# All 64 first down tiles in two-part form, their sums between the operations of the best-sixteen chain

**Profile.** How to read it: one execution, slowest core, us unless ns; L and a number is a source line. 1 busy time by engine, 2 the same in 40 slices (tenths; PEclk the granted TensorE clock), 3 DMA queues, 4 the chain that set the end, 5 groups by cost and what they waited for, 6 DMA issues and landing times.

```text
span 1331.9 us, 25692 instructions
## 1 busy us (share of the span) xinstructions
PE 1317.9 (99%) x8196; PEld 1136.5 (85%) x8196; DVE 770.9 (58%) x1681; ACT 706.0 (53%) x1138; POOL 1054.9 (79%) x466
## 2 busy tenths in 40 slices
PE   9999999999999999999999999999999999999997
PEld 9798888888788887899998888888888888888886
DVE  5765644446426534289992588888787777311113
ACT  7355555556365455345564444444555555565564
POOL 7665788887897876968888877777887777888885
PEclk9999999999999999999999999999999999999999
DMA  8554687774757544745555555555555555665652
GB/s 310 195 181 168 222 313 283 284 268 133 243 198 273 194 155 144 262 136 189 186 177 187 178 172 173 173 165 168 176 185 173 174 173 177 233 205 190 196 195 96
DMA packets 73132, 263.19 MB, mean 198 GB/s; under 512 B 8224, under 2 KB 9120, under 8 KB 72704
## 3 DMA queue, kind: packets, MB, share of 16 engines
q1 hardware_dynamic: 73088, 262.63, 58.2%
HBM read 259.98 MB, written 2.62 MB: 197 GB/s over the span
## 4 chain that ended last, share of the span: by engine, by line
PE 91%; DVE 3%; POOL 2%; issue 2%; ACT 1%; DMA 1%; POOLq 0%; DVEq 0%; ACTq 0%
PE bank L1047 16%; PE bank L1072 15%; PE bank L1074 15%; PE bank L1073 15%; PE bank L1048 8%; PE bank L1024 4%; PE bank L1026 4%; PE bank L1025 4%; PE bank L1596 2%; PE bank L1051 2%; POOL wlo L477 2%; PE bank L1050 1%; PE bank L1216 1%; DMA raw<-stream 1%; PE bank L1578 1%
## 5 line engine op out<-in xcount | busy, mean ns | idle before, releaser
L477 POOL TENSOR_TENSOR wlo<-raw,whi 128x1024 fp32r<-128x1024 f32 x432 | 1039.9, 2419 | 247.8 <-ACT whi L555 246.3
L555 ACT ACTIVATE whi<-raw 128x1024 fp32r<-128x1024 f32 x432 | 455.1, 1057 | 291.1 <-PE bank L1074 224.9
L1047 PE MATMUL bank<-xhl,whi 128*128 128x512 f32 x959 | 346.0, 400 | 0.8 <-POOL wlo L477 0.4
L1072 PE MATMUL bank<-whi,xhl 128*128 128x512 f32 x792 | 312.6, 395 | 1.3 <-POOL wlo L477 0.8
L1074 PE MATMUL bank<-whi,xhl 128*128 128x512 f32 x792 | 308.7, 390 | 0.0
L1073 PE MATMUL bank<-wlo,xhl 128*128 128x512 f32 x792 | 308.3, 389 | 0.0
L1048 PE MATMUL bank<-xhl,wlo 128*128 128x256 f32 x959 | 269.0, 281 | 0.0
L1047 PEld LDWEIGHTS bank<-xhl,whi 128*128 128x128 f32 x959 | 180.4, 188 | 41.4 <-issue 1.5
L1048 PEld LDWEIGHTS bank<-xhl,wlo 128*128 128x128 f32 x959 | 181.2, 189 | 5.1 <-issue 0.2
L1072 PEld LDWEIGHTS bank<-whi,xhl 128*128 128x128 f32 x792 | 148.7, 188 | 34.0 <-POOL wlo L477 1.5
L1074 PEld LDWEIGHTS bank<-whi,xhl 128*128 128x128 f32 x792 | 148.7, 188 | 31.6
(11 more groups left out here) (337 smaller groups left out, 1530.6 us busy)
## 6 DMA issues: line engine op xcount, KB each, us to landing
raw<-stream SPq DMA_DIRECT2D x432, 512.0 KB, 3.3
arena<-ada SPq DMA_DIRECT2D x48, 512.0 KB, 4.9
arena<-rows SPq DMA_DIRECT2D x5, 512.0 KB, 7.1
xs<-x SPq DMA_DIRECT2D x2, 512.0 KB, 5.1
arena<-rows SPq DMA_DIRECT2D x1, 1024.0 KB, 7.0
x_spill<-xs SPq DMA_DIRECT2D x1, 1024.0 KB, 6.4
xs<-x_spill SPq DMA_DIRECT2D x1, 1024.0 KB, 5.3
arena<-hgmask SPq DMA_DIRECT2D x1, 512.0 KB, 6.7
```

The source lines that it names most:

```text
L477: nc.gpsimd.tensor_tensor(wlo[:, slot, :], raw[:, slot, :], whi[:, slot, :].bitcast(F32), ALU.subtract).then_inc(lo_done, 1)
L555: nc.scalar.activation(whi[:, slot, :], raw[:, slot, :], ACT.Copy).then_inc(hi_done, 1)
L1047: nc.tensor.matmul(dst, h_, xhl[:, k, :, :], start=(k == 0), stop=False)
L1072: nc.tensor.matmul(bank[b][:, :], ah[:, ts], whi[:, slot, cs], start=start, stop=False)
```

**Timings so far.**

| | before |
|---|---|
| time of the profiled execution, us | 1333.71 |
| its span, us | 1331.9 |
| TensorE busy | 1317.9 us, 99% |
| VectorE busy | 770.9 us, 58% |
| ScalarE busy | 706.0 us, 53% |
| GpSimd busy | 1054.9 us, 79% |
| mean granted TensorE clock | 0.998 |
| share of TensorE in the chain of waits that ended last | 91% |

**Task.**

```python
def peer(h, w_q, keys1, keys2, expert_down, expert_up):
    q = jnp.einsum('btd,dq->btq', h, w_q).reshape(B, T, H, 2, PEER_DQ // 2)
    s1 = jnp.einsum('bthc,kc->bthk', q[..., 0, :], keys1)
    s2 = jnp.einsum('bthc,kc->bthk', q[..., 1, :], keys2)
    v1, i1 = lax.top_k(s1, K)          # K = 16 of 128 keys, 8 heads, 256 tokens
    v2, i2 = lax.top_k(s2, K)
    cand = (v1[..., :, None] + v2[..., None, :]).reshape(B, T, H, K * K)
    cidx = (i1[..., :, None] * PEER_NKEYS + i2[..., None, :]).reshape(B, T, H, K * K)
    top_s, pos = lax.top_k(cand, K)
    idx = jnp.take_along_axis(cidx, pos, axis=-1)
    g = jax.nn.softmax(top_s, axis=-1)
    ...
        a = jax.nn.gelu(jnp.einsum('pd,ped->pe', xx, expert_down[ii]), approximate=False)
        return jnp.einsum('pe,ped->pd', gg * a, expert_up[ii])
```

**Change tried.** All 64 first down tiles take the two-part form. Their sums are placed by a count at build time: after each operation of the chain an estimate of its length is added, and whenever 2.08 have been gathered one sum is emitted (the count begins at -2.5). The two reductions of 128 x 6400 are in four parts each. The transposes of the chosen experts now follow tile 58 in place of tile 56. In f_tile and f_tile_wide the matmuls with the high part of the weights come first and wait only for that; those with the low part follow behind a second wait.

```diff
-SUMMED_AT = 44
+CHOSEN_AT = 58
...
             def expert_units(c, i):
...
-                if c < SUMMED_AT:
-                    act.wait_ge(tile_used, k + (T_PEER + c + 1))
-                else:
-                    act.wait_ge(S("expert_sum"), k + (c - SUMMED_AT + 1))
+                act.wait_ge(S("expert_sum"), k + (c + 1))
...
-                src = bank[(4 if c < SUMMED_AT else 1) + c % 2][:, 0:T]
+                src = bank[1 + c % 2][:, 0:T]
...
-            EXP_AT = 40
+            EXP_AT = 44
...
             def f_tile(slot, count, dst, turned=None, ks=range(KC)):
-                pe.wait_ge(lo_done, count)
+                pe.wait_ge(hi_done, count)
                 for k in ks:
...
                     nc.tensor.matmul(dst, h_, xh[:, k, :], start=(k == 0), stop=False)
                     nc.tensor.matmul(dst, h_, xl[:, k, :], start=False, stop=False)
-                    last = nc.tensor.matmul(dst, l_, xh[:, k, :], start=False, stop=(k == KC - 1))
+                pe.wait_ge(lo_done, count)
+                for k in ks:
+                    last = nc.tensor.matmul(dst, split_of(slot, k)[1], xh[:, k, :], start=False, stop=(k == KC - 1))
...
+            def f_tile_wide(slot, count, dst):
+
+                pe.wait_ge(hi_done, count)
+                for k in range(KC - 1):
+                    nc.tensor.matmul(dst, split_of(slot, k)[0], xhl[:, k, :, :], start=(k == 0), stop=False)
                 pe.wait_ge(lo_done, count)
+                for k in range(KC):
+                    nc.tensor.matmul(dst[:, 0:T], split_of(slot, k)[1], xh[:, k, :], start=False, stop=False)
+                nc.tensor.matmul(dst, split_of(slot, KC - 1)[0], xhl[:, KC - 1, :, :], start=False, stop=True)\
+                    .then_inc(tile_used, 1)
...
             def expert_f(c, i):
...
-                f_tile(c % R, k + (T_PEER + c + 1), bank[4 + c % 2][:, 0:T])
+                f_tile_wide(c % R, k + (T_PEER + c + 1), bank[4 + c % 2][:, :])
...
+            def summed(c, i):
+                k = 0 if i is None else i * R
+                v.wait_ge(tile_used, k + (T_PEER + c + 1))
+                if c >= 2:
+                    v.wait_ge(S("expert_act"), k + (c - 1))
+                both_ = bank[4 + c % 2][:, :].rearrange("p (a t) -> p t a", a=2)
+                nc.vector.tensor_reduce(bank[1 + c % 2][:, 0:T], both_, AX.X, ALU.add).then_inc(S("expert_sum"), 1)
+
+            spent, sums_made = [-2.5], [0]
+
+            def between(us):
+
+                spent[0] += us
+                if spent[0] >= 2.08:
+                    spent[0] -= 2.08
+                    summed(sums_made[0], None)
+                    sums_made[0] += 1
+
+            def best16(vals, work, top_v, top_i, lists, us):
                 for n in lists:
                     own(nc.vector.max(top_v[:, n, 0:8], vals[:, n, :]))
+                    between(us - 0.01)
...
-            best16(scs, scr, pv, pI, range(32))
+            best16(scs, scr, pv, pI, range(32), 0.2)
...
+                    between(0.8)
...
-            best16(cand, cand2, tv, tp, range(16))
+            best16(cand, cand2, tv, tp, range(16), 0.13)
             own(nc.vector.tensor_copy(tpf, tp.bitcast(U32)))
             ttt(tg, tv, tv[:, :, 0:1].to_broadcast([P, 16, 16]), ALU.subtract).then_inc(S("top_shift"), 1)
...
+            between(2.5)
...
-                own(nc.vector.tensor_reduce(tid[:, ls, :].rearrange("p a b -> p (a b)"), eqs, AX.X, ALU.add))
+                    at = slice(8 * tt + l, 8 * tt + l + 2)
+                    own(nc.vector.tensor_reduce(tid[:, at, :].rearrange("p a b -> p (a b)"), eqs[:, 16 * l:16 * l + 32, :],
+                                                AX.X, ALU.add))
+                    between(1.73)
...
             own(tsc(tiu.bitcast(U32), tiu.bitcast(U32), 127, None, ALU.bitwise_and)); own.sync()
+            between(2.08)
             own(nc.vector.tensor_copy(t1f, tp.bitcast(U32)))
             own(nc.vector.tensor_copy(t2f, tiu.bitcast(U32)))
+            between(2.08)
...
-            for c in range(SUMMED_AT, SUMMED_AT + R):
+            for c in range(sums_made[0], CHOSEN_AT):
                 summed(c, None)
```

More of the change, by code:

```diff
@@ L953, in _ @@
             nc.scalar.activation(tg, tg, ACT.Exp).then_inc(S("top_exp"), 1)
-            for c in range(EXP_AT, SUMMED_AT):
-                expert_units(c, None)
-            with act.Fori(0, (HALF - SUMMED_AT) // R) as i:
+            with act.Fori(0, (HALF - EXP_AT) // R) as i:
                 for u in range(R):
-                    expert_units(SUMMED_AT + u, i)
+                    expert_units(EXP_AT + u, i)
             act.wait_ge(S("weighted"), 2)
@@ L1015, in _, with split_of @@
         def _(pe):
+            def split_of(slot, k):
+                return whi[:, slot, k * P:(k + 1) * P], wlo[:, slot, k * P:(k + 1) * P]
             def f_tile(slot, count, dst, turned=None, ks=range(KC)):
-                pe.wait_ge(lo_done, count)
+                pe.wait_ge(hi_done, count)
                 for k in ks:
@@ L1022, in f_tile @@
                         pe.wait_ge(S("turned_lo"), turn(turned, 4, k // 2 + 1))
-                    h_, l_ = whi[:, slot, k * P:(k + 1) * P], wlo[:, slot, k * P:(k + 1) * P]
+                    h_, _ = split_of(slot, k)
                     nc.tensor.matmul(dst, h_, xh[:, k, :], start=(k == 0), stop=False)
                     nc.tensor.matmul(dst, h_, xl[:, k, :], start=False, stop=False)
-                    last = nc.tensor.matmul(dst, l_, xh[:, k, :], start=False, stop=(k == KC - 1))
+                pe.wait_ge(lo_done, count)
+                for k in ks:
+                    last = nc.tensor.matmul(dst, split_of(slot, k)[1], xh[:, k, :], start=False, stop=(k == KC - 1))
                 if KC - 1 in ks:
@@ L1036, in first_two @@
                             between(n - base)
-            def f_tile_wide(slot, count, dst, turned=None, ks=range(KC)):
+            def f_tile_wide(slot, count, dst):
+                pe.wait_ge(hi_done, count)
+                for k in range(KC - 1):
+                    nc.tensor.matmul(dst, split_of(slot, k)[0], xhl[:, k, :, :], start=(k == 0), stop=False)
                 pe.wait_ge(lo_done, count)
[L1042 to L1051, removed]
+                for k in range(KC):
+                    nc.tensor.matmul(dst[:, 0:T], split_of(slot, k)[1], xh[:, k, :], start=False, stop=False)
+                nc.tensor.matmul(dst, split_of(slot, KC - 1)[0], xhl[:, KC - 1, :, :], start=False, stop=True)\
+                    .then_inc(tile_used, 1)
@@ L1053, in two_wide @@
             def two_wide(base, at, turned):
-                for k in range(0, KC, 2):
+                for pair in range(KC // 2):
+                    pe.wait_ge(S("turned_lo"), turn(turned, 4, pair + 1))
                     for n in range(2):
-                        f_tile_wide((base + n) % R, base + n + 1, bank[at + n][:, :], turned, range(k, k + 2))
+                        slot, dst = (base + n) % R, bank[at + n][:, :]
+                        pe.wait_ge(lo_done, base + n + 1)
+                        (h0, l0), (h1, l1) = split_of(slot, 2 * pair), split_of(slot, 2 * pair + 1)
+                        nc.tensor.matmul(dst, h0, xhl[:, 2 * pair, :, :], start=(pair == 0), stop=False)
+                        nc.tensor.matmul(dst[:, 0:T], l0, xh[:, 2 * pair, :], start=False, stop=False)
+                        nc.tensor.matmul(dst[:, 0:T], l1, xh[:, 2 * pair + 1, :], start=False, stop=False)
+                        last = nc.tensor.matmul(dst, h1, xhl[:, 2 * pair + 1, :, :], start=False,
+                                                stop=(pair == KC // 2 - 1))
+                        if pair == KC // 2 - 1:
+                            last.then_inc(tile_used, 1)
@@ L1601, in _ @@
                 expert_f(c, None)
-            with pe.Fori(0, SUMMED_AT // R - 1) as i:
+            with pe.Fori(0, CHOSEN_AT // R - 1) as i:
                 for u in range(R):
                     expert_f(R + u, i)
[L1606 to L1615, removed]
+            for c in range(CHOSEN_AT - CHOSEN_AT % R, CHOSEN_AT):
+                expert_f(c, None)
             pe.wait_ge(S("chosen"), 1)
@@ L1622, in _ @@
             last.then_inc(S("chosen_T"), 1)
-            with pe.Fori(0, (HALF - CHOSEN_AT) // R) as i:
-                for u in range(R):
-                    expert_f_wide(CHOSEN_AT + u, i)
+            for c in range(CHOSEN_AT, HALF):
+                expert_f(c, None)
             def weights16(j, i):
@@ L1633, in _ @@
             for u in range(R):
-                expert_f_wide(HALF + u, None)
+                expert_f(HALF + u, None)
             with pe.Fori(0, HALF // R - 1) as i:
@@ L1637, in _ @@
                 for u in range(R, 2 * R):
-                    expert_f_wide(HALF + u, i)
+                    expert_f(HALF + u, i)
             def expert_m(c, i, per=R, **kw):
@@ L2278, in _ @@
             LOWEST = -3.0e38
```

(31 more changed lines are left out.)

**Effect.** Run time went up by 0.7%.

The changed kernel took 1343.45 us, the median of 6 runs (1341.12 to 1346.15), beside 1333.91 us (1333.33 to 1334.16) for the kernel before: a ratio of 1.007, with a 95% interval of 1.0059 to 1.008. It is slower by 9.5 us. The profiled execution took 1341.12 us, with a span of 1339.3 us.

What follows compares the result with a forecast made beforehand. TensorE was taken to bound the kernel, VectorE's added sums fitting in total. Gains of 3 us (2.6 and 0.5) against losses of 5 left it about 2 us longer: 1335.6 us, between 1330.5 and 1340.5 us.

Steps and rivals of the forecast that it cites:

- gains of 3 us: On TensorE: 2.6 us from turning 44 three-part tiles into two-part ones, 0.5 us more from starting tiles on high parts.
- losses of 5: TensorE's time lost to late VectorE: some 2.6 us at the first sum, about 1.5 us at each of two later places.
- VectorE would be late in three places only: In the chain: late only at the first sum, the subtraction with copies around it, and the integer operations at the end.
- Two-part tiles gain 0.06 us each: First down tiles: gelus 2.82 us apart for two-part tiles, 2.88 for three-part; 44 tiles turned over save 2.6 us.
- Starting a tile on its high parts gives 0.5 us: Tiles on TensorE: starting on high parts before low parts are there gives 0.5 us more, TensorE being 99% busy.
- A sum can be about 1.5 us late, hardly at all under a table load: Two buffers: sum and gelu must fit the next tile's 2.82 us; hardly any lateness where a 1.28 us load precedes the gelu.
- The first sum costs 2.6 us: Third tile: first sum follows 25 of 32 maxima, its gelu done at 586.8 us, tile could start at about 584.2.
- The subtraction and the integer operations at the end cost about 1.5 us each: Chain on VectorE: the 2.62 us subtraction with copies counts as 2.5 us, takes over 4; end integer operations alike.
- The operations divided in four no longer hinder: Chain on VectorE: the operations divided in four no longer make sums late; no loss counted for them.

**Why the prediction was wrong.**

Forecast were 1335.6 us and a range of 1330.5 to 1340.5 us; measured were 1343.45 us, beside 1333.91 us before. The direction was right, the size was not: gains of 3 us were set against losses of 5 (the three losses named, of 2.6, 1.5 and 1.5 us, add up to 5.6), and against the kernel with all late sums but one cured the losses were 14.2 us. The step that failed is that VectorE would be late in three places only. The waits in those three cost 5.7 us, as was forecast; six waits elsewhere cost 5.4 us more, and restarts and tiles behind table loads came on top.

**The main cause of the loss** is that VectorE came late to single sums, and TensorE, which has only two buffers for its tiles, waited for the gelus behind them: nine waits, 11.1 us in all in the profiled run, where the kernel before has none. Most of that lateness is not VectorE's own work. In these runs an operation of VectorE that reads two SBUF tiles, or copies, casts or scales from SBUF to SBUF, did not run beside GpSimd's subtraction of 2.4 us, which makes the low part of every weight tile; it stood until that was over. A scaling of 16 elements took 2.33 us instead of 0.18, and ended at 749.58 us, where GpSimd's subtraction ended at 749.54. With an operand of each such operation of the chain in PSUM, and every sum where it was, the kernel took 1333.28 us, 10.2 us less, and six of the nine waits (7.4 us) were gone. That the operations are not long by themselves was seen with all sums moved up, their count begun at 0 in place of -2.5: additions of 128 x 32 that fell into gaps of GpSimd took 0.18 us with both operands in SBUF, and those of 128 x 256 that met it 2.56 us; in the changed kernel it was 1.20 and 0.42 us.

The page "SBUF — State Buffer" of the Trainium skill, section "Who interferes with whom", states this (DVE is VectorE): "A DVE instruction with at most one SBUF input, outside the 2-port perf modes, does not contend with GpSimd", while one with two SBUF inputs, beside a GpSimd instruction that reads SBUF, or a copy, cast or scaling in such a mode, does, and whichever comes second waits until the first is through. The traces agree: while GpSimd worked, an addition with an operand in PSUM took 0.18 us, and the same addition from SBUF 1.20 us on average.

The steps, one by one:

- *Two-part tiles gain 0.06 us each.* The size came out by luck. A three-part tile took 2.88 us, and the new order of matmuls brought a two-part tile from 2.82 to 2.79 us, so 0.09 us each were to be had. But in the changed kernel's loops with their table loads one tile in four took 2.92 us, and four took 11.30 us in place of 11.52, which is 0.06 us each.
- *Starting a tile on its high parts gives 0.5 us.* Too small: with only the new order of matmuls put into the kernel before, it took 1329.8 us beside 1334.06 us, 4.3 us less. The 0.03 us for each of its 84 two-part tiles are 2.5 us of that.
- *A sum can be about 1.5 us late, hardly at all under a table load.* The mechanism was right: eight of the nine waits are for a gelu that comes late behind a late sum. Under a load there was no room at all: ten more tiles took about 0.13 us longer behind a load, though the sum ahead of that load was in time. With the loads taken out of the loops the kernel took 1334.95 us, though seven waits, 6.2 us, stayed.
- *The first sum costs 2.6 us.* The wait was 2.56 us. With the count of the sums begun at 0 it was gone, and the kernel took 1335.78 us.
- *The subtraction and the integer operations at the end cost about 1.5 us each.* They cost 1.64 and 1.51 us in the profiled run. This too is in part luck: the subtraction took 2.61 us because it met GpSimd again; in the runs without table loads and with the sums moved up it took 0.41 us.
- *VectorE is late in three places only.* This is the step that failed. The chain's other operations were taken to be as long as in the trace before, or as counted at build time. In that trace the last scaling took 0.43 us, from 699.54 us on, in a gap of GpSimd from 698.00 to 699.84 us; in the changed kernel it took 2.57 us, and with the short scaling before it, and a table load of 1.28 us ahead of the gelu, it cost 1.53 us of TensorE's time. The candidate additions were counted as 0.8 us each at build time; they took between 0.2 and 2.4 us, and cost 1.29, 1.07 and 0.39 us at three tiles. The trace before already gave the hint: six additions of one shape, 128 x 32, had a mean of 0.94 us, beside 0.22 us for twice as many elements.

```profile
L2307 DVE TENSOR_TENSOR arena<-arena 128x32 f32<-128x32 f32 x6 | 5.3, 935 | 0.0
...
L2307 DVE TENSOR_TENSOR arena<-arena 128x64 f32<-128x64 f32 x2 | 0.4, 224 | 0.0
```

- *The operations divided in four no longer hinder.* Not quite: behind one of them, of 1.82 us, a sum came late, a table load followed, and that cost 0.96 us.
- *The losses are 5 us.* In the profiled run the first 64 down tiles took 194.9 us, and 180.7 us in the kernel without loads in the loops, with the sums moved up and with operands in PSUM. So 14.2 us were lost: 10.2 us of waits for gelus (11.1 less the 0.9 that stay), some 2.2 us at eight restarts more, and most of the rest in the tiles behind table loads. A restart costs about 0.27 us beyond the wait itself: the third tile ended 5.63 us after the second, which is the usual 2.79, the wait of 2.56 and 0.28.

What stays open: the median lies 2.3 us above the profiled run. Its first down tile began at 576.73 us, while four kernels with the same program up to there began at 577.5 to 578.7 us in their profiled runs; so an early start, which had nothing to do with the sums, can be some 1 to 2 us of it. The mean granted clock of the six runs is 0.998 in the fastest (1341.12 us) and 0.996 in the slowest (1346.15 us), but only the fastest left a trace.

**What to carry to other kernels.**

Before putting short operations into a chain on VectorE, look at each form's durations one by one: where the same shape takes now 0.2 and now 2.4 us while GpSimd works, the length is a wait, and no count at build time can place anything by it; an operand in PSUM took the wait away here. With two buffers, each single delay counts and not the total: 58 sums fitted easily into the 164 us of their tiles, and still cost some 14 us, until nearly all of them came in time. Several cures of one lateness do not add up: no loads in the loops, sums moved up and operands in PSUM gained 8.5, 7.7 and 10.2 us alone, and 16.0 together.

**What the runs showed of the hardware.**

In these kernels the table load inside a loop came back in every pass where the function before the loop needed another table: 17 loads of 1.28 us from 570 to 765 us, and 3 when a gelu of one column stood ahead of each loop. The kernel before has 12, because four gelus stand between the exponential and its second loop, which has none in it; the change took these away, and so brought five loads more.

A wait of TensorE can cost more than its length. In the profiled run with the operands in PSUM the granted clock fell after the wait of 2.55 us for the first gelu. The stretches of that run (us, PE busy, PEld, DVE, ACT, POOL, then the granted clock, DMA share and GB/s):

```profile
577.00:583.00 6.00, 6.00 (x39) 5.38 (x38) 5.76 (x25) 0.00 (x0) 0.00 (x0) 1.00 0.02 10
583.00:586.00 3.00, 0.45 (x4) 0.13 (x2) 2.96 (x15) 1.75 (x3) 0.00 (x0) 0.89 0.00 0
586.00:590.00 4.00, 4.00 (x12) 3.32 (x13) 2.81 (x18) 2.19 (x3) 3.06 (x2) 0.50 0.00 0
590.00:594.00 4.00, 4.00 (x19) 3.49 (x19) 2.50 (x17) 1.33 (x2) 1.92 (x2) 0.73 0.66 210
594.00:600.00 6.00, 6.00 (x37) 5.25 (x35) 5.31 (x33) 3.02 (x5) 4.50 (x2) 1.00 0.34 124
```

At 0.50, which is 1.2 GHz, seven wide matmuls took 3.35 us in place of 1.88. This tile and the next ended 7.80 and 3.43 us after the one before them, where the changed kernel has 5.63 and 2.79: the fall cost 2.8 us. After the same wait in the changed kernel (2.56 us) the clock stayed at 1.00. No row shows why the two runs differ there, so one profile of a kernel with such waits does not tell its median.
